# Two of eight squares of a feed-forward quarter, done by VectorE instead of GpSimd

### Which function is being tuned?

```
h   = rmsnorm(x);  u = h @ W_in                      # split into gate_b, gate_c, v, x_r, g
y_A = gate_b * causal_conv3(gate_c * v)
y_B = rg_lru(causal_conv4(x_r)) * gelu(g)            # block-diagonal gates, scan over time
x   = x + concat[rmsnorm(y_A), rmsnorm(y_B)] @ W_out
h   = rmsnorm(x)
z   = square(relu(h @ w_mlp_in))                     # 1024 -> 4096
x   = x + z @ w_mlp_out                              # 4096 -> 1024
out = rmsnorm(x)
```

### What does the change do?

The squares of z tiles 0 to 5 of a quarter stay on GpSimd; those of tiles 6 and 7 are done by VectorE, at the same entries of PLAN, and count on a semaphore of their own. TensorE and ScalarE wait on the semaphore of the engine that wrote or read the tile. (The helper relu_no is renamed ffn_no.)

```diff
+NZG = 6
...
+            def z_in(n):
+                if n % 8 < NZG:
+                    return g_z, NZG * (n // 8) + n % 8 + 1
+                return v_z, (8 - NZG) * (n // 8) + n % 8 - NZG + 1
...
@@ tensor, second-layer unit
                                 if g == 8:
-                                    e.wait_ge(g_z, 32 * c + 8 * q + f + 1)
+                                    e.wait_ge(*z_in(32 * c + 8 * q + f))
...
@@ scalar, relu
                         if n >= NRT:
-                            e.wait_ge(g_z, n + 1 - NRT)
+                            e.wait_ge(*z_in(n - NRT))
...
@@ vector
+                    elif kind == "z" and i % 8 >= NZG:
+                        n = ffn_no(c, i)
+                        e.wait_ge(a_rl, n + 1)
+                        e.tensor_tensor(out=zb[:, i % 8, :], in0=rt[n % NRT][:], in1=rt[n % NRT][:], op=ALU.mult).then_inc(v_z, 1)
                     elif kind == "add":
...
@@ gpsimd
-                    elif kind == "z":
-                        n = relu_no(c, i)
+                    elif kind == "z" and i % 8 < NZG:
+                        n = ffn_no(c, i)
                         e.wait_ge(a_rl, n + 1)
                         e.tensor_tensor(out=zb[:, i % 8, :], in0=rt[n % NRT][:], in1=rt[n % NRT][:], op=ALU.mult).then_inc(g_z, 1)
```

More of the change, by code:

```diff
@@ L305, in build @@
         v_cv, v_ct, v_cy, v_ysR, v_ysC = sem("v_cv"), sem("v_ct"), sem("v_cy"), sem("v_ysR"), sem("v_ysC")
-        v_wo, v_add, v_fin = sem("v_wo"), sem("v_add"), sem("v_fin")
+        v_wo, v_z, v_add, v_fin = sem("v_wo"), sem("v_z"), sem("v_add"), sem("v_fin")
         g_pre, g_his, g_hst, g_y = sem("g_pre"), sem("g_his"), sem("g_hst"), sem("g_y")
@@ L327, in mlp_in, with ffn_no @@
             return slot, d_fr[slot], 16 * len(range(16 + (slot - 16) % NMLP, n + 1, NMLP))
-        def relu_no(s, i):
+        def ffn_no(s, i):
             return 32 * s + 8 * (i // 16) + i % 8
@@ L495, in _ @@
                             if i3 % 16 < 8:
-                                e.wait_ge(a_rl, relu_no(s3, i3) + 1)
+                                e.wait_ge(a_rl, ffn_no(s3, i3) + 1)
                             else:
-                                e.wait_ge(v_add, relu_no(s3, i3) + 1)
+                                e.wait_ge(v_add, ffn_no(s3, i3) + 1)
                         bank = banks[5 + u % 3]
```

### Where does the old version spend its time?

One profiled execution on the slowest core, in us unless ns is written; L12 is line 12 of the kernel. 1 busy time (PEld: TensorE's weight loads), 2 busy tenths in 40 slices (PEclk: granted clock), 3 DMA queues, 4 the chain that ended last, 5 costly groups with the idle time before them and its releaser, 6 DMA issues.

```text
span 1738.6 us, 24827 instructions; the slowest of 8 cores (1729.9 to 1738.6 us)
## 1 busy us (share of the span) xinstructions
PE 1578.4 (91%) x7072; PEld 694.4 (40%) x7072; DVE 909.1 (52%) x1158; ACT 883.5 (51%) x1509; POOL 465.1 (27%) x610
## 2 busy tenths in 40 slices
PE   4567999999999998999999999999999999999997
PEld 1222344444434443444434444444434444344443
DVE  1465355636555375644557355563655446573322
ACT  3673566436662466625664356633666246642212
POOL 1220233213331133321332123321333113331321
PEclk9888999999999999999999999999999999999999
DMA  8997579957332463344623364333733345331632
GB/s 190 208 213 227 161 185 228 213 193 242 124 142 99 184 199 131 141 165 147 222 106 138 146 193 171 121 122 129 234 146 146 113 166 182 122 132 63 216 123 97
DMA packets 43331, 281.63 MB, mean 162 GB/s; under 512 B 4928, under 2 KB 4928, under 8 KB 13120
## 3 DMA queue, kind: packets, MB, share of 16 engines
q1 hardware_dynamic: 39456, 252.78, 41.0%
q0 software_dynamic: 3744, 27.26, 9.6%
HBM read 263.25 MB, written 44.04 MB: 177 GB/s over the span
## 4 chain that ended last, share of the span: by engine, by line
PE 46%; ACT 14%; DVE 13%; issue 12%; POOL 7%; DMA 6%; ACTq 1%; DVEq 0%; POOLq 0%; SPq 0%
PE bank L521 15%; PE bank L509 11%; PE bank L488 10%; PE bank L456 8%; ACT s_tr L527 6%; DVE s_acc L664 4%; DVE s_acc L707 4%; POOL s_gl L819 3%; DVE s_ti L703 3%; DMA s_fring<-wf 3%; DMA ws<-s_fring 2%; PE bank L417 2%; POOL s_z L833 2%; ACT s_rt L527 2%; ACT s_xh L527 1%
## 5 line engine op out<-in xcount | busy, mean ns | idle before, releaser
L521 PE MATMUL bank<-s_z,s_fring 128*128 128x512 bf16 x2048 | 481.6, 383 | 39.1 <-POOL s_z L833 33.9
L509 PE MATMUL bank<-s_hTb,s_fring 128*128 128x512 bf16 x2048 | 466.9, 379 | 12.7 <-DVE s_x L758 12.7
L833 POOL TENSOR_TENSOR s_z<-s_rt 128x512 bf16<-128x512 f32 x256 | 298.7, 1170 | 560.6 <-ACT s_rt L527 560.5
L456 PE MATMUL bank<-s_hTa,s_mring 128*128 128x512 bf16 x1664 | 399.1, 385 | 20.5 <-DMA s_mring<-wf 10.7
L521 PEld LDWEIGHTS bank<-s_z,s_fring 128*128 128x128 bf16 x2048 | 200.9, 98 | 293.8 <-issue 65.7
L758 DVE TENSOR_TENSOR s_x<-bank,s_x 128x512 f32<-128x512 f32 x256 | 171.8, 685 | 255.2 <-PE bank L521 255.0
L509 PEld LDWEIGHTS bank<-s_hTb,s_fring 128*128 128x128 bf16 x2048 | 199.2, 98 | 255.5 <-issue 19.2
L527 ACT ACTIVATE s_sq<-s_x 128x512 bf16<-128x512 f32 x192 | 119.3, 627 | 336.9 <-DVE s_x L747 208.6
L456 PEld LDWEIGHTS bank<-s_hTa,s_mring 128*128 128x128 bf16 x1664 | 164.9, 99 | 226.3 <-issue 38.7
L664 DVE SCALAR_TENSOR_TENSOR s_acc<-s_xh,s_pv,s_acc 128x512 f32<-128x512 f32 x192 | 160.9, 838 | 111.8 <-ACT s_acc L527 63.2
L527 ACT ACTIVATE s_rt<-bank 128x512 f32<-128x512 f32 x256 | 150.0, 590 | 122.0 <-PE bank L509 121.2
(11 more groups left out here) (58 smaller groups left out, 1149.8 us busy)
## 6 DMA issues: line engine op xcount, KB each, us to landing
s_fring<-ws SPq DMA_DIRECT2D x112, 1024.0 KB, 6.0
s_mring<-ws SPq DMA_DIRECT2D x70, 1024.0 KB, 6.7
s_fring<-wf POOLq DMA_DIRECT2D x20, 1024.0 KB, 17.0
ws<-s_fring SPq DMA_DIRECT2D x20, 1024.0 KB, 11.7
s_x<-x SPq DMA_DIRECT2D x32, 512.0 KB, 12.7
y<-s_x SPq DMA_DIRECT2D x32, 512.0 KB, 5.8
s_mring<-wf POOLq DMA_DIRECT2D x6, 1024.0 KB, 35.4
ws<-s_mring SPq DMA_DIRECT2D x6, 1024.0 KB, 26.2
```

The lines of the kernel that those rows point to most:

```text
L456: mm = e.matmul(banks[pos % 2][:], lhsT=wv[:, k, k0:k0 + 128], rhs=hTa[:, k, :], start=(k == 0), stop=(k == 7))
L509: mm = e.matmul(bank[:], lhsT=wv[:, k, f0:f0 + 128], rhs=hTb[:, k, :], start=(k == 0), stop=(k == 7))
L521: mm = e.matmul(bank[:], lhsT=wv[:, f % 4, j * 128:(j + 1) * 128], rhs=zb[:, f, :], start=(f == 0), stop=(f == 7))
L833: e.tensor_tensor(out=zb[:, i % 8, :], in0=rt[n % NRT][:], in1=rt[n % NRT][:], op=ALU.mult).then_inc(g_z, 1)
```

### What were the times without the change?

| | |
|---|---|
| median of 3 runs | 1741.71 us (1740.73 to 1741.92) |
| the profiled execution | 1740.18 us, span of its slowest core 1738.6 us |
| PE (TensorE) busy | 1578.4 us, 91% |
| DVE (VectorE) busy | 909.1 us, 52% |
| ACT (ScalarE) busy | 883.5 us, 51% |
| POOL (GpSimd) busy | 465.1 us, 27% |
| the squares, line 833 | 256 on POOL, 298.7 us, mean 1170 ns |
| the adds, line 758 | 256 on DVE, 171.8 us, mean 685 ns |

### Faster or slower?

The edit cost 0.6% of the run time.

The changed kernel takes 1751.95 us (median of three runs) against 1741.35 us, a ratio of 1.006 with a 95% interval of 1.004 to 1.008: 10.6 us slower. The profiled execution has a span of 1750.4 us on its slowest core, against 1738.6 us. VectorE is busy for 935.8 us (909.1 before) and GpSimd for 384.8 us (465.1).

A forecast was written before the change was run, and what follows sets the result against it. The kernel was taken as bound by TensorE's program order. Seven chunks at 2.3 - 1.2 - 0.3 us lose 5.6 us, the last gives back 1.4: net about +4 us, with partial relief of contention 1745 us, range 1733 to 1757 us.

The forecast's parts named there:

- slower the likeliest: Whole kernel: slower by over 0.2% at chance 0.45, within 0.2% at 0.28, faster by over 0.2% at 0.27.
- Third quarter: Third quarter of each of seven chunks: eighth square queues behind VectorE's three convolution taps, about 2.3 us lost each.
- the price of a wait: TensorE's waits for GpSimd's squares, 33.9 us over 32 quarters, counted as all that can be removed directly.
- First quarter: First quarter of each of seven chunks: two squares behind VectorE's scan end near 831.8, about 1.2 us gained.
- Second quarter: Second quarter of each of seven chunks: only the shorter square counts, some 0.3 us gained.
- the relu of the eighth tile comes late: Second quarter: ScalarE's relu comes late, so only the shorter square counts, some 0.3 us.
- The last pass: Last chunk's four quarters: each gives back 0.34 us, 1.4 us gained in all.
- Reading the order of the queue from the planned times: Third quarter: plan puts VectorE's taps (15.5 us) just ahead of the eighth square (15.6 us), about 2.3 us lost.
- The strongest way to the other side: VectorE's chain 0.8 us shorter in two quarters per chunk, taps full speed, third quarter loses 1.4 us: about 1733 us.

### Why the direction was right and the size was not

The main cause: the seven passes that interleave a chunk's mixer with feed-forward work ("mixed passes") have four quarters each, and TensorE's second-layer matmuls of a quarter need all eight of its squares. In the third quarter of each pass the eighth square stands behind the three convolution taps in VectorE's in-order queue. TensorE, which had waited 5.0 us for squares in those seven quarters in all, waits 21.6 us, and the lower clock behind the longer wait costs 9.4 us more on the slowest core (3.2 us on the least touched); the third quarters grow from 340.0 to 365.6 us. With only those squares put back on GpSimd the kernel took 1729.63 us, and with all 64 moved squares left on VectorE but the eighth of the third quarters put ahead of the taps 1731.65 us, against 1751.95 us for the change and 1741.35 us before. So the other moves gain 10 to 12 us, and the one place in the queue loses 20 to 22 us.

The prediction said 1745 us, between 1733 and 1757 us, with slower the likeliest; 1751.95 us was measured. It had four terms, for the quarters of the mixed passes and for the last pass, which is feed-forward work alone.

- Third quarter, forecast 2.3 us lost in each of seven. The wait came out as forecast: 21.6 - 5.0 = 16.6 us, or 2.4 us each. But the quarters lost 25.6 us, 3.7 us each. The step that failed is the price of a wait: it was taken as idle time alone. Behind it the granted clock fell, to 0.71 and 0.82 in two stretches of one chunk, as matmuls started 0.43 us apart instead of 0.216 us. With twelve matmuls put into that wait, which repeat sums already made, the granted clock behind it was 1.00 and the kernel took 1745.1 us, 6.8 us less than the change, though the square came as late. The Trainium skill's page "TensorE: Matmul & The Clock Gate" (Part 1, What's actually happening) says that the clock is gated by how busy TensorE has been, between 1.2 and 2.4 GHz; the trace agrees, as 0.43 and 0.216 us are a factor of two.
- First quarter, forecast 1.2 us gained in each. The wait shortened by 15.7 - 8.5 = 7.2 us, 1.0 us each, but the quarters by 16.4 us, 2.3 us each. The same step failed here to the other side: before, the lower clock behind the 2.2 us wait cost 11.1 us on the core that was read, and behind the 1.2 us wait that is left it doesn't fall.
- Second quarter, forecast 0.3 us gained in each; it lost 0.5 us each (327.5 to 330.9 us). TensorE's waits for the squares there shortened by 1.1 us in all, half of the 2.1 us forecast, but its waits for VectorE's adds ahead of second-layer units grew from 5.0 to 7.0 us, and the rest is spread over smaller items. The prediction saw that the relu of the eighth tile comes late, but not that VectorE then stands at the square until it comes, 2.52 us in one quarter, with its next work behind it. That this is what delays the adds is likely and not shown: no run isolates it. With only the third quarters' squares moved the second quarters took 327.8 us, and 330.9 to 333.7 us in every run with their own squares on VectorE.
- The last pass, forecast 1.4 us gained, gained 0.4 us: in its first quarter VectorE still had the last chunk's output scaling to do, and the two squares queued behind it; the other three gained 0.4 us each in the wait (0.73 to 0.34 us).

Over all seven passes the terms were, in this order and with + for time lost, +16.1, -8.4, -2.1 and -1.4 us, 4.2 us in sum; they measured +25.6, -16.4, +3.4 and -0.4 us, 12.2 us in sum on the two cores that were read (their spans differ by 11.8 us, the runs by 10.6 us). The term of the third quarters was thus short by 9.5 us and that of the first by 8.0 us, both for the price of a wait, and the two errors nearly cancel in the sum: that is luck. Of the 8 us by which the sum was too small, 5.5 us lie in the second quarters, and their cause stays open.

Reading the order of the queue from the planned times (taps at 15.5 us, square at 15.6 us) was what made the direction right. The strongest way to the other side, the taps at full speed and only 1.4 us lost in each third quarter, didn't come: the first tap took 1.52 us beside GpSimd's product, against 0.47 us where the squares had run beside the product instead. (Its 1733 us isn't the sum of its terms: 1.4 us lost against 1.2, 0.3 and twice 0.8 us gained, seven times, and 1.4 us gained in the last pass, come to about 1728 us.)

### What carries over to other kernels?

When work moves to another in-order engine, ask for every place what stands ahead of it in that engine's queue at that moment; mean busy shares (VectorE 52%, GpSimd 27%) say nothing of it. One planned time, moved by 0.2 us, turned a change that cost 10.6 us into one that gains about 10 us (1731.65 us). And a wait of TensorE is to be priced with the clock behind it, where a wait is taken away as much as where one is added: here the clock gave back 11.1 us in one kind of quarter and took 9.4 us in another. Look at the granted clock of the stretch after each long wait before adding waits up.

### What did the runs show of the hardware that was not expected?

- A wait of TensorE cost more than itself: seven waits of 2.2 us in the first quarters of the kernel before (15.7 us) were followed by 11.1 us of lost clock on the core that was read. What is lost varies: by core, the granted clock fell to its lower level (1.2 GHz) behind five to seven of those seven waits, and behind two to six of the seven waits of about 3 us in the third quarters of the changed kernel (3.2 to 9.4 us lost). With only the third quarters changed it fell to 0.64 behind one wait of 2.2 us and stayed at 1.00 behind another 207 us later. The length of the wait alone doesn't decide: behind the waits of about 2.2 us in the second quarters of the changed kernel it didn't fall on the slowest core, and on the slowest core of the run with matmuls in the third quarters' wait it fell behind four of the seven such waits. Behind the waits of about 1.2 us that the squares on VectorE left in the first quarters it fell in no trace. Work that is thrown away can pay: with 84 more matmuls the kernel took 6.8 us less.
- A square on VectorE took between 665 and 1786 ns. The tile z in the trace of the changed kernel (count, then duration in ns as least/median/most, first and last start in us, shape):

```profile
L764 DVE TENSOR_TENSOR s_z<-s_rt x64: 665/684/1786, 214.6 to 1723.9; 128x512 bf16<-128x512 f32 x64
```

The long ones began while GpSimd's product was running: in one first quarter two squares in a row took 2.36 us, and the second of them 1.78 us, while that product ran for 1.53 us. The page "SBUF — State Buffer" of the Trainium skill (Who interferes with whom) says that a VectorE instruction with two SBUF inputs contends with a GpSimd instruction that reads SBUF, and calls the pair of ports that they share an exclusive lock. The trace agrees: the longest square took 1786 - 665 = 1.12 us more than the shortest, close to the 1.23 us for which the product ran on after that square began. The first tap, which reads one tile, was stretched as well, 1.52 us beside the product and 0.47 us where it began after the product.
